# Halo tokens of a hybrid attention and pooling layer: channel-major input without a norm, and the norm applied to values and keys

**Profile.** How to read it: one execution, slowest core, us unless ns; L and a number is a source line. 1 busy time by engine, 2 the same in 40 slices (tenths; PEclk the granted TensorE clock), 3 DMA queues, 4 the chain that set the end, 5 groups by cost and what they waited for, 6 DMA issues and landing times.

```text
span 1554.5 us, 27551 instructions; the slowest of 8 cores (1547.5 to 1554.5 us)
## 1 busy us (share of the span) xinstructions
PE 1518.4 (98%) x10245; PEld 931.1 (60%) x10368; DVE 623.9 (40%) x908; ACT 552.4 (36%) x1135; POOL 87.3 (6%) x169
## 2 busy tenths in 40 slices
PE   6899999999999999999999999999999999999999
PEld 5756749656964856849565954765444444444444
DVE  4787643264424355543264425255422211113221
ACT  3665635243434533445234424443631111110000
POOL 0000000000000000000000000000000101000100
PEclk9999999999999999999999999999999999999999
DMA  9796641223131333331224032234546566552862
GB/s 239 190 257 163 158 80 22 46 49 61 30 55 38 58 64 69 56 69 17 47 49 74 17 55 46 52 64 74 122 71 108 100 108 107 100 88 55 174 212 102
DMA packets 42866, 137.85 MB, mean 89 GB/s; under 512 B 6897, under 2 KB 8049, under 8 KB 39537
## 3 DMA queue, kind: packets, MB, share of 16 engines
q0 software_dynamic: 23488, 85.35, 32.8%
q1 hardware_dynamic: 14496, 42.29, 8.5%
q10 hardware_dynamic: 4754, 8.45, 1.9%
HBM read 206.40 MB, written 10.49 MB: 140 GB/s over the span
## 4 chain that ended last, share of the span: by engine, by line
PE 91%; DMA 4%; DVE 2%; issue 2%; ACT 1%; SPq 0%; another core or an unknown queue 0%; DVEq 0%; POOL 0%; ACTq 0%; POOLq 0%
PE p_pp L720 50%; PE p_pp L698 20%; PE p_pp L849 5%; PE p_psc L832 4%; PE p_pnd L832 4%; PE p_pS L849 2%; DMA s_wr<-w_in 1%; PE p_psc L793 1%; PE p_pnd L809 1%; DMA s_xt<-xh 1%; PE p_pnd L746 1%; DMA s_rot<-s_qS 1%; PE p_psc L713 1%; PE p_pS L770 1%; PE p_pS L782 1%
## 5 line engine op out<-in xcount | busy, mean ns | idle before, releaser
L720 PE MATMUL p_pp<-s_hTo,s_wr 128*128 128x512 bf16 (+2 forms) x3427 | 728.1, 364 | 11.0 <-DVE s_hTo L1110 2.6
L720 PEld LDWEIGHTS p_pp<-s_hTo,s_wr 128*128 128x128 bf16 x3504 | 329.9, 99 | 342.9 <-issue 6.8
L698 PE MATMUL p_pp<-s_wr,s_hTo 128*128 128x256 bf16 x1536 | 176.3, 273 | 0.1
L698 PEld LDWEIGHTS p_pp<-s_wr,s_hTo 128*128 128x128 bf16 x1536 | 161.0, 118 | 6.5
L698 PE MATMUL p_pp<-s_wr,s_hTh 128*128 128x256 bf16 x1344 | 159.4, 273 | 0.0
L720 PE MATMUL p_pp<-s_hTh,s_wr 128*128 128x512 bf16 (+1 forms) x753 | 150.8, 352 | 2.7 <-DMA s_wr<-w_in 1.9
L698 PEld LDWEIGHTS p_pp<-s_wr,s_hTh 128*128 128x128 bf16 x1344 | 146.8, 136 | 3.4
L1266 POOL DMA_DIRECT2D s_wr<-w_in x127 | 67.3, 531 | 1156.7 <-PE p_pp L720 749.7
L1152 DVE TENSOR_SCALAR s_kS<-p_pp,s_cst 128x512 bf16<-128x512 f32 (+1 forms) x96 | 68.5, 714 | 151.6 <-ACT s_sqh L970 77.9
L992 ACT ACTIVATE s_E<-p_psc,s_kn 128x128 bf16<-128x128 f32 (+2 forms) x384 | 108.5, 380 | 43.8 <-PE p_psc L793 43.8
L970 ACT ACTIVATE s_sq<-p_pp 128x512 bf16<-128x512 f32 (+1 forms) x112 | 64.5, 576 | 148.8 <-PE p_pp L720 148.8
(11 more groups left out here) (106 smaller groups left out, 1223.9 us busy)
## 6 DMA issues: line engine op xcount, KB each, us to landing
s_wr<-w_in POOLq DMA_DIRECT2D x127, 512.0 KB, 5.3
s_xt<-xh SPq DMA_DIRECT2D x23, 1024.0 KB, 10.7
s_wr<-w_y POOLq DMA_DIRECT2D x16, 512.0 KB, 5.4
s_wo<-w_out POOLq DMA_DIRECT2D x16, 512.0 KB, 9.0
s_xr<-xh ACTq DMA_DIRECT2D x32, 256.0 KB, 4.0
out<-s_ob SPq DMA_DIRECT2D x32, 256.0 KB, 3.8
pt_spill<-s_pt SPq DMA_DIRECT2D x8, 256.0 KB, 9.0
s_pT<-pt_spill SPq DMA_DIRECT2D x1, 2048.0 KB, 10.8
```

Source lines behind the costliest of these rows:

```text
L698: ins = t.matmul(P[:, 256 * c:256 * c + 256], lhsT=lhs(kc), rhs=wr[:, ws:ws + 2, kc, :], start=kc == 0, stop=kc == KC - 1)
L720: ins = t.matmul(P[:, 0:n], lhsT=w_ap, rhs=h[:, kc, lo:lo + n], start=kc == 0, stop=kc == KC - 1)
```

**Starting point.**

| | us |
|---|---|
| time, median of 3 runs | 1555.81 |
| fastest and slowest of them | 1555.54, 1647.14 |
| time of the profiled execution | 1555.87 |
| its span on the slowest core | 1554.5 |
| TensorE matmul, busy | 1518.4 (98%) |
| TensorE weight load, busy (overlaps) | 931.1 (60%) |
| VectorE, busy | 623.9 (40%) |
| ScalarE, busy | 552.4 (36%) |
| share of TensorE in the chain that ended last | 91% |
| DMA over the span | 137.85 MB, 89 GB/s |

**Reference program.**

```
h = rms_norm(x, norm_gain)                       # x * rsqrt(mean(x^2) + 1e-6) * gain, D_MODEL = 2048
proj = einsum('bsd,de->bse', h, w_in)            # 16384 columns: q, k, v (3072 each), z_attn, u_pool, z_pool, gates
q = rms_norm(q.reshape(B, S, 3, 8, 128), q_norm_gain)
k = rms_norm(k.reshape(B, S, 3, 8, 128), k_norm_gain)
for g, (window, dilation) in enumerate(((128, 1), (512, 4), (2048, 16))):
    o_g, lse_g = dilated_window_attention(rope(q_g), rope(k_g), v_g, window, dilation)
attn = sum_g softmax_g(lse)_g * o_g
y_attn = (attn * silu(z_attn)) @ w_branch_attn
y_pool = (pool(u_pool) * silu(z_pool)) @ w_branch_pool
x = x + (sigmoid(g_attn) * y_attn + sigmoid(g_pool) * y_pool) @ w_out
```

**Patch.** The halo is no longer normed and turned on the chip. A second input `xc` holds the halo's raw x channel-major in tiles of 128 tokens, laid out by the host; VectorE multiplies each such tile (16 of them now, since the last 128 halo tokens are a tile of their own) by the gain of each channel straight into `hTh` (step "hx"). Only the nine tiles of own tokens are still transposed, the last of which holds 16 tokens. The norm of the halo tokens, which is a factor of each token, is made apart: 21 loads of 128 halo rows each, in the order in which the values of each group take them ("load"), a square and sum of each on ScalarE ("norm"), and logarithm and exponential in six parts ("norms"). ScalarE multiplies the halo values by it as it takes them out of PSUM, half a bank at a time. A key is normed by itself later, so it needs no factor; instead its epsilon is multiplied by the token's mean square, as a bias of the logarithm (groups 0 and 1) or through a VectorE add (group 2). The values of the second block move behind its keys and queries, and the second pair's key norms are finished by a step of their own ("ke").

```diff
-TILES = [("o", i) for i in range(9)] + [("h", i) for i in (14, 13, 12)] + [("h", i) for i in range(12)]
+
+
+TILES = [("o", i) for i in range(9)] + [("h", i) for i in (15, 14, 13, 12)] + [("h", i) for i in range(12)]
+LAST_TILE = len(TILES) - 1
+
+NORMS = [(1, q) for q in range(4)] + [(2, q) for q in range(16)] + [(0, 0)]
+NORM_PARTS = ((0, 4), (4, 8), (8, 12), (12, 16), (16, 19), (19, 21))
...
-    (1, 2): [("t", 9, 0)], (2, 2): [("t", 9, 1), ("f", 11)], (3, 1): [("m", 0, 0)], (3, 2): [("t", 10, 0)],
-    (3, 3): [("t", 10, 1)], (4, 2): [("m", 0, 1)], (4, 3): [("f", 12)], (6, 2): [("m", 1, 0)],
...
+    (2, 2): [('h', 11)],
...
+    (8, 1): [('h', 13), ('l', 0)],
...
+    (14, 1): [('h', 15), ('q', 0)],
+    (16, 1): [('l', 2)],
+    (16, 4): [('h', 16)],
...
+    (36, 1): [('h', 23), ('q', 4), ('l', 6)],
+    (38, 1): [('q', 5), ('l', 7)],
+    (38, 4): [('h', 24)],
...
+    (70, 3): [('q', 20)],
+    (70, 4): [('r', 5)],
...
+def v_order(g):
+
+    return [8, 9, 10, 11] + list(range(8)) if g == 2 else list(range((NV[g] + 1) // 2))
...
+        return [({"h": "hx", "l": "load", "q": "norm", "r": "norms", "m": "map"}[s[0]],) + s[1:]]
...
-    steps += [("first16",), ("up", 0)] + front(9) + front(10)
-    steps.append(("up", 1))
+    steps += [("up", 0), ("up", 1), ("hx", 9), ("hx", 10)]
...
-        row += [("v", n, t) for t in range((NV[g] + 1) // 2)]
+        values = [("v", n, t) for t in v_order(g)]
+        row += values if n != 1 else []
...
+        if n == 1:
+            row += values
+            last_q[2], last_q[3] = len(row) - 3, len(row) + 2
...
+        if u in (2, 3):
+            put(last_q[2] + 2, 4, ("ke", u))
...
+        nx_t = [place("nx0", [128, D], F32, at=R_at + 3 * 4 * D), place("nx1", [128, D], F32, at=R_at + 4 * 4 * D),
+                place("nx2", [128, D], F32, at=aT_at), place("nx3", [128, D], F32, at=aT_at + 4 * D)]
+        ns = place("ns", [128, 24], F32, at=limit - 96)
+        eps_t = cst[:, C_IC:C_IC + 45]
...
-                        t.wait_ge(*on("a_tp", ("turn", 11, 0)))
-                        t.wait_ge(*on("v_tp", ("turn", 11, 1)))
-                        t.wait_ge(*on("a_h16", 0))
-                    if part == 0 and pair == 0 and n == 1:
-                        t.wait_ge(*on("a_tp", ("turn", 23, 0)))
-                        t.wait_ge(*on("v_tp", ("turn", 23, 1)))
+                        t.wait_ge(*on("v_hx", 12))
...
+                if part == 0 and key == ("qk", 2, "k", 0):
+                    t.wait_ge(*on("v_hx", LAST_TILE))
...
-                elif what == "ev" and step[1] > 8 and step[2] == 0:
-                    j = step[1]
-                    ti = TILES[j][1]
-                    a.wait_ge(*on("tp", ("turn", j, 0)))
-                    a.copy(out=hTh[:, 0:8, ti * 128:ti * 128 + 128],
-                           in_=tp_t[0].rearrange("p (k c) -> p k c", c=128)).then_inc(*up("a_tp", ("turn", j, 0)))
-                elif what == "first16":
-                    a.wait_ge(*on("v_tp", ("turn", 8, 1)))
-                    a.copy(out=hTh[:, :, THALO - PRE:THALO], in_=hTo[:, :, 0:PRE]).then_inc(*up("a_h16", 0))
+                elif what == "load":
+                    n = step[1]
+                    b = norm_buffer(n)
+                    earlier = [k for k in range(n) if norm_buffer(k) == b]
+                    if earlier:
+                        a.wait_ge(*on("a_ns", earlier[-1]))
+                    elif b < 2:
+                        a.wait_ge(*on("tp", ("turn", 8, 1)))
+                    else:
+                        a.wait_ge(*on("sc", ("map", 7, 1)))
+                        a.wait_ge(*on("v_pt", ("map", 7, 1)))
+                    g, q = NORMS[n]
+                    rows = {0: xh[1920:THALO, :], 1: xh[1536 + q:THALO:4, :], 2: xh[q:THALO:16, :]}[g]
+                    a.dma_start(out=nx_t[b][:], in_=rows).then_inc(*up(f"d_n{b}", n, 16))
+                elif what == "norm":
+                    n = step[1]
+                    X = nx_t[norm_buffer(n)]
+                    a.wait_ge(*on(f"d_n{norm_buffer(n)}", n))
+                    a.activation(out=X[:], in_=X[:], func=AF.Square, accum_out=ns[:, n:n + 1]).then_inc(*up("a_ns", n))
+                elif what == "norms":
+                    i = step[1]
+                    n0, n1 = NORM_PARTS[i]
+                    R = norms_at(n0, n1)
+                    if i == 0:
+                        a.wait_ge(*on("v_dT", 7))
+                    a.wait_ge(*on("a_ns", n1 - 1))
+                    a.activation(out=R, in_=ns[:, n0:n1], func=AF.Ln, bias=float(D * EPS)).then_inc(*up("a_nr", (i, 0)))
+                    a.wait_ge(*on("a_nr", (i, 0)))
+                    a.activation(out=R, in_=R, func=AF.Exp, scale=-0.5,
+                                 bias=float(0.5 * np.log(D))).then_inc(*up("a_nr", i))
...
+                    halo = [norm_of(n, 2 * pair + c) for c in range(k)]
+                    for m in halo:
+                        if n < 3 and m is not None:
+                            a.wait_ge(*on("a_nr", [i for i, (n0, n1) in enumerate(NORM_PARTS) if n0 <= m < n1][0]))
+                    if halo == [None] * k:
+                        ins = a.copy(out=vS_t[n % 2][:, 2 * pair:2 * pair + k, :],
+                                     in_=held_in(key)[:, 0:256 * k].rearrange("p (t c) -> p t c", c=256))
+                    else:
+                        for c, m in enumerate(halo):
+                            o_ap, i_ap = vS_t[n % 2][:, 2 * pair + c, :], held_in(key)[:, 256 * c:256 * c + 256]
+                            if m is None:
+                                ins = a.copy(out=o_ap, in_=i_ap)
+                            else:
+                                ins = a.activation(out=o_ap, in_=i_ap, func=AF.Copy, scale=norm_at(m))
+                    ins.then_inc(*up("a_v", key))
...
+                elif (what == "kn" and step[1] not in (2, 3) and step[2] == last_kn(UNITS[step[1]][0])) or what == "ke":
...
+                    if UNITS[u][0] < 2:
+                        halo, own = {0: ([0], (K[:, 1:9], pS[:, 1:9])),
+                                     1: ([0, 3, 6, 9], [x.rearrange("p (r c) -> p r c", c=3)[:, :, 1:3] for x in (K, pS[:, 0:12])])}[
+                                         UNITS[u][0]]
...
+                        for c in halo:
+                            e = c + 9 * UNITS[u][0]
+                            a.activation(out=K[:, c:c + 1], in_=pS[:, c:c + 1], func=AF.Ln, bias=eps_t[:, e:e + 1])
+                        a.activation(out=own[0], in_=own[1], func=AF.Ln,
+                                     bias=float(128 * EPS)).then_inc(*up("a_rr", ("ln", step)))
+                    else:
+                        a.wait_ge(*on("v_kb", step if what == "ke" else u))
+                        a.activation(out=K, in_=K, func=AF.Ln).then_inc(*up("a_rr", ("ln", step)))
...
+                elif what == "hx":
+                    j = step[1]
+                    ti = TILES[j][1]
+                    if j == 9:
+                        v.wait_ge(*on("d_gc", 0))
+                    v.wait_ge(*on(f"d_x{x_buffer(j)}", j))
+                    v.tensor_tensor(out=hTh[:, :, 128 * ti:128 * ti + 128],
+                                    in0=xt_t[x_buffer(j)][:].rearrange("p (k c) -> p k c", k=KC),
+                                    in1=gc[:].rearrange("p (k c) -> p k c", c=1).broadcast_to([128, KC, 128]),
+                                    op=ALU.mult).then_inc(*up("v_hx", j))
...
+                    for n0, n1, o_ap in {0: [(0, 4, eps_t[:, 9:21:3])], 5: [(19, 20, eps_t[:, 36:37]), (20, 21, eps_t[:, 0:1])]}.get(
+                            i, [NORM_PARTS[i] + (eps_t[:, 17 + NORM_PARTS[i][0]:17 + NORM_PARTS[i][1]],)]):
+                        ins = v.tensor_scalar(out=o_ap, in0=ns[:, n0:n1], scalar1=128 * EPS / D, scalar2=128 * EPS * EPS,
+                                              op0=ALU.mult, op1=ALU.add)
+                    ins.then_inc(*up("v_eps", i))
...
+                    v.tensor_tensor(out=kn_t[u % 2][:], in0=pS[:, 0:24], in1=eps_t[:, 21:45],
+                                    op=ALU.add).then_inc(*up("v_kb", u))
...
+                elif what == "ke":
+                    u = step[1]
+                    v.wait_ge(*on("v_eps", 5))
+                    v.wait_ge(*on("v_kb", u))
+                    v.tensor_tensor(out=kn_t[u % 2][:], in0=kn_t[u % 2][:], in1=eps_t[:, 21:45],
+                                    op=ALU.add).then_inc(*up("v_kb", step))
...
+                elif what == "hx" and step[1] + 3 <= LAST_TILE:
+                    s.wait_ge(*on("v_hx", step[1]))
+                    tokens(step[1] + 3)
...
+        xc = np.ascontiguousarray(xh[:THALO].reshape(16, 128, KC, 128).transpose(0, 3, 2, 1)).reshape(THALO, D)
```

More of the change, by code:

```diff
@@ L87 @@
 }
+FIRST_LATE = 8
 SMALL = {
[14 rows of a table removed]
+    (2, 2): [('h', 11)],
+    (3, 1): [('m', 0, 0)],
+    (4, 2): [('m', 0, 1)],
+    (5, 1): [('h', 12)],
+    (6, 2): [('m', 1, 0)],
+    (6, 3): [('m', 1, 1)],
```

(164 more changed lines are left out.)

22 lines of the change are left out of this document (10 added, 12 removed), and 12 rows, old and new, of the table SMALL.

**After the run.** The edit hardly moved the run time (+0.26%).

The changed kernel takes 1560.64 us in the median of 20 runs, against 1555.84 us for the kernel before (20 runs). The ratio is 1.0026, 95% interval 1.0018 to 1.0034: 4.0 us slower, beyond the uncertainty.

The account below looks back on a forecast made before the run. The prediction took TensorE to set the time where the change acts, with room on VectorE and ScalarE. Its sum was 1555.8 - 17.5 - 1.6 - 0.5 + 3 = 1539.2 us, predicted as 1539 us, range 1533 to 1549 us.

Parts of the forecast that it names:

- 17.5 us of transposes: On TensorE: 240 transposes of halo tiles are removed, taking 17.5 us of its busy time with them.
- about 2 us of waits: On TensorE: 1.6 us waiting for the halo transposes' input, plus 0.5 us of the idle time from 180 to 240 us.
- 3 us given back: On TensorE: weights and small rotary transfers land somewhat later, one in a few may reach it; 3 us added.
- the 19.6 us taken away: On TensorE: 17.5 us of halo transposes, 1.6 us waiting for their input and 0.5 us of handover idle time, all subtracted.
- the DMA share from stretches at 240 and 360 us: DMA engines: share 0.15 to 0.33; some 21 MB more should raise it well above half but not fill.
- the squares lie mostly past 240 us: On ScalarE: 21 squares of 1910 ns instead of 15, mostly past 240 us, where it is busy 24 to 27 of 60.
- VectorE's multiplications: On VectorE: 23 multiplications of 2350 ns become 8 and 16 of about the same length; no change to the sum.
- ScalarE's squares: On ScalarE: 21 squares of 1910 ns instead of 15, 40 us in all.
- the split evictions: Value evictions of about 600 ns split in two, a few hundred ns more each, hidden by three PSUM banks for projections.
- The way to the slow side that the forecast named: ScalarE's order and queues: squares and loads precede evictions and rotary transfers, costing 25 us, ending at 1561; held unlikely.

**Why the prediction was wrong.**

The forecast was a gain of 17 us: 17.5 us of transposes and about 2 us of waits taken from TensorE, 3 us given back for later transfers. Measured were 4.0 us in the other direction (ratio 1.0026, interval 1.0018 to 1.0034). In the terms of that sum, the 3 us given back were 13 us, and of the 19.6 us taken away 9 us were gained.

**The main cause is the traffic of the 21 norm loads, 22 MB more on DMA engines that were already busy.** With these loads cut to 16 of 2,048 columns, and the squares with them, the changed kernel took 1547.6 us, 9.2 us below the kernel before by the ratio of 0.9941. So the loads cost 13 us, and all the rest of the change gains 9. With the squares alone cut and the loads in full the ratio was 1.0028 (1.0010 to 1.0045), so ScalarE's work has no part in the 13 us that this could show, 2.5 us at most. With only the first four loads cut it was 0.9989: these four cost 6 us, the other 17 some 7. The forecast had the mechanism (transfers land later, some waits reach TensorE) and gave it 3 us.

Two readings failed there. The first is where the loads fall. The forecast took the DMA share from stretches at 240 and 360 us, 0.15 and 0.33, and wrote that the squares lie mostly past 240 us. By the trace after, the loads were issued from 92 to 317 us, eleven of them before 230 us, and ten of the 21 squares ran before 240 us. There the engines' share before was 0.68 (100 to 180 us) and 0.55 (180 to 240 us), and it became 0.94 and 0.86. The second is whose transfers are late. From 100 to 300 us, in the view of the DMA issues, first before and then after (KB each, median us to landing):

```profile
s_wr<-w_in POOLq DMA_DIRECT2D x17, 512.0 KB, 7.1
s_xt<-xh SPq DMA_DIRECT2D x8, 1024.0 KB, 8.3
...
s_rot<-s_qS SPq DMA_DIRECT2D x4, 32.0 KB, 3.2
```

```profile
s_wr<-w_in POOLq DMA_DIRECT2D x19, 512.0 KB, 11.1
s_xt<-xc SPq DMA_DIRECT2D x9, 1024.0 KB, 13.1
...
s_rot<-s_qS SPq DMA_DIRECT2D x6, 32.0 KB, 4.7
```

Weights, tiles and the small rotary transfers of queries all land later by half, though they are issued by other engines than the norm loads. With the norm loads cut to 16 columns the same three took 7.3, 9.8 and 2.5 us, so most of the delay is these loads'. VectorE waits for them in its order, and TensorE waits for VectorE: 1.9 us at 229 us for turned queries in the kernel after, 2.4 us in the median of the cores, and with narrow norm loads nothing on any core. (A wait of 2.5 us at 216 us is not the loads': 2.6 us of it stood with narrow ones.) The Trainium skill, in "DMA: Bandwidth & Descriptors", section "Issuing engines are not separate DMA queues", says that transfers started by scalar, sync or gpsimd run on the same 16 DMA engines and interleave; by that, a queue of their own does not shelter the other queues from the norm loads. The trace agrees: the weights, issued by gpsimd, landed in 7.1 us before, in 11.1 us with the norm loads of ScalarE beside them, and in 7.3 us with these cut.

**The clock added to the bill.** The forecast priced a wait at its own length. In the kernel after, a wait could bring TensorE from 2.4 to 1.2 GHz for the work behind it. The mean clock over the span was 0.993 against 0.999 on the slowest core, which is an estimate of at most 9 us (0.006 of 1557.6), and 0.996 against 0.999 in the middle of the eight, at most 5; at most, since part of the low clock falls into the waits themselves. No run took the clock's part out alone. A close look, in columns of PE busy, granted clock, DMA share and GB/s:

```profile
210.00:215.00 5.00, 3.96 (x18) 1.00 1.06 271
215.00:220.00 5.00, 3.47 (x13) 0.67 1.01 230
220.00:225.00 5.00, 5.00 (x26) 0.99 0.83 243
225.00:230.00 5.00, 3.09 (x17) 1.00 0.37 52
230.00:235.00 5.00, 5.00 (x27) 0.66 0.90 281
```

TensorE is idle 2.5 us across 215 us, and 215 to 220 us run at 0.67; it idles again to 229 us, and 230 to 235 us run at 0.66 although it is busy all five. With the norm loads narrow the clock was 1.00 from 100 to 240 us, even behind the same wait. Here is the work behind it, first with full norm loads and then with narrow ones:

```profile
216.53 3.44 PE L810 MATMUL p_pp<-s_hTo,s_wr 128*128 128x512 bf16 x8 [2.51 <-DVE s_qS L1321]
```

```profile
211.51 1.89 PE L810 MATMUL p_pp<-s_hTo,s_wr 128*128 128x512 bf16 x8 [2.56 <-DVE s_qS L1321]
```

**The transposes were mis-sized.** The term of 17.5 us was busy time, which counts a group's last transpose to its end (219 ns each) while the next matmul already runs. In the trace of before the eight at 78.47 us show as 0.61 us, but the next matmul starts at 78.92 us, 0.45 us later:

```profile
78.47 0.61 PE L746 MATMUL p_pnd<-s_ident,s_xn 128*128 128x128 bf16 x8
78.92 1.34 PE L720 MATMUL p_pp<-s_hTo,s_wx 128*128 128x346 bf16 x8
```

Thirty groups are 13.4 us, not 17.5. The Trainium skill, in "TensorE: Matmul & The Clock Gate", section "Back-to-back issue gap", gives N/2.4 + 2.5 ns as the gap of one isolated matmul, about 56 ns at 128 columns; the trace has that figure, 0.445/8 = 56 ns, though in a stream. The same section's figure for a stream of weight loads and matmuls, about 81 ns, does not fit this trace, and the measurement decides.

**Not all of that was on the path.** When 210 of the 240 transposes were left out of the kernel before, and nothing else was altered, it gained 7.5 us (ratio 0.9952) of the 11.7 that they occupy. From 66 to 106 us, where the DMA share was already 0.98 before, the stretch gave 1.3 of 3.1 us: TensorE came sooner to data that wasn't there, and its wait at the pooling maps grew from 0.4 to 1.8 us on the same core. The changed kernel does worse in this stretch, 42.8 us instead of 39.4; 2.7 us of that are the norm loads', since with narrow ones it took 40.1 us. One link is the buffer of the pooling result: its store took up to 19 us to land, VectorE stood 8.7 us for it, and TensorE 7.5 us at the maps. With a third buffer for the result the stretch took 38.4 us. But the whole kernel gained only 2.3 us (ratio 1.0011), because the next stretch grew from 60.4 to 63.5 us. The halo tiles themselves were not taken out or delayed, so how much of the early loss is theirs stays open; VectorE waited 7.0 us for the store even with the norm loads narrow.

**What held.** VectorE's multiplications, ScalarE's squares and the split evictions took what the rows said. They cost little: one wait of 1.3 us at 301 us, behind a square, is the only long one that went when the squares were cut. The way to the slow side that the forecast named, 21 squares and loads that hold TensorE 1.2 us each and end at 1561 us, comes near the measured time by luck: only one such hold behind a square stands in the trace, and the cost was the traffic. From 375 us on the two kernels differ by about 1 us. With narrow norm loads and the third buffer together the kernel took 1545.5 us, ratio 0.9928, 11.2 us below before, of the 13.4 us of the transposes. The stretch before 106 us alone is 3.0 us short there, and the cause was not settled.

**What to carry to other kernels.**

A change that saves TensorE work by reading the input once more moves the cost to the DMA engines: lay the issue times of the new transfers on the DMA share of those very stretches, and not of a quieter stretch nearby. The share alone does not tell what lands late. From 66 to 106 us, at 0.98, TensorE's lost work was worth less than half of its size. From 106 us to the first values, with narrow norm loads and a share of 0.89, the kernel gained all of it (5.1 us for 4.5 us of transposes). So look at landing times and waits as well, and price a new wait with the slow matmuls that may stand behind it. The two rows, of before and of narrow norm loads (PE busy, granted clock, DMA share, GB/s):

```profile
66.00:106.00 40.00, 37.41 (x292) 0.96 0.98 240
```

```profile
106.00:180.00 74.00, 73.09 (x460) 1.00 0.89 197
```

Size a removed instruction by the distance to the start of the next one, not by its busy time.

**What the runs showed of the hardware.**

The clock's fall does not follow from the length of a wait alone. In the kernel before TensorE waited 1.9 us for weights up to 218 us and the clock stayed at 1.00. A wait of 2.2 us near 1116 us, in both kernels on the same core, was followed by 1.00 before and by 0.97 (1120 to 1140 us) after, where eight matmuls of 512 columns behind it took 3.36 us instead of 1.89. So one and the same wait may cost 2 us or nearly 4. A store of 256 KB from the same buffers landed in 2.0 us at 168 us and in 11.9 us at 91 us in the kernel before, and in 18.8 us at 85 us in the kernel after.
